# Expert stage of a transformer step: from split fp32r weights, one expert at a time, to plain fp32 weights with four experts in the column groups

### What does this kernel compute?

```python
# xn: 256 x 1024; w1, w3: 32 x 1024 x 512; w2: 32 x 512 x 1024; all fp32
grp  = argmax(xn @ w_group + b_group)                 # 1 of 4 groups
el   = (xn @ w_router + b_router)[that group]         # 8 experts in a group
wgt  = p_grp * softmax(top_k(el, 2))                  # two experts for a token
for each expert e, with xb the tokens that chose it:
    y[tokens] += wgt * ((silu(xb @ w1[e]) * (xb @ w3[e])) @ w2[e])
```

### Which lines change?

Each expert gets 32 places (`SLOTS` = 32) and its tokens' activations stay plain fp32. A batch is four experts. For each of 48 steps (8 batches, 6 steps: w1 in two halves, w3 in two, w2 in two) TensorE goes through 4 k-blocks, and in each through the four experts. Expert e's 32 token columns are the stationary, its weights stream as they landed, and the product goes to partitions 32e to 32e + 31 of one bank. That bank then holds all four experts' rows. ACT's and DVE's passes over the weights, the folds and the split of the hidden rows are gone. Hidden rows are turned by plain transposes (`turn_hidden`). The output rows keep their split, and one scatter serves four experts. The gathers cover eight experts at a time, in two banks in turn. Weights are loaded in the order of the steps, four halves for a step, and SP waits for `moe_steps`, which TensorE raises once a step. The branch for overfull experts is rewritten for the same ring order.

```diff
-SLOTS = 64
+SLOTS = 32
+STEPS = 6
+PICKS = 2 * BATCH * SLOTS
 ...
+        def moe_unit(b, step, e):
+            u = (STEPS * b + step) * BATCH + e
+            return MOE_AT + u // 2, u % 2
 ...
-            def portion(e, g, dst, stationary):
-                pe.wait_ge(S("w_hi"), turn_of[e, g] + 1)
+            def expert_step(b, step):
+                dst = bank[3 if step in (2, 3, 5) else 2]
+                if b and step in (0, 2):
+                    pe.wait_ge(S("out_lo"), 2 * b - 1 + step // 2)
+                if step == 0 and b % 2 == 0:
+                    pe.wait_ge(S("gath_read"), 2 * b + 4)
+                if step == 4:
+                    pe.wait_ge(S("hid_ready"), b + 1)
+                for e in range(BATCH):
+                    half_ready(pe, *moe_unit(b, step, e))
                 for k in range(4):
-                    nc.tensor.matmul(dst, lhsT=stationary(k), rhs=hi_of(e, g)[:, k, :],
-                                     start=k == 0 and g in (0, 2, 4, 5), stop=False)
-                wait_lo(pe, e, g)
-                for k in range(4):
-                    mm = nc.tensor.matmul(dst, lhsT=stationary(k), rhs=portion_of(slot_lo, e, g)[:, k, :], start=False,
-                                          stop=k == 3 and g in (1, 3, 4, 5))
-                mm.then_inc(S("w13_used" if g < 4 else "w2_used"), 1)
+                    for e in range(BATCH):
+                        if step < 4:
+                            at = SLOTS * (BATCH * (b % 2) + e)
+                            lhsT = gathered[:, b // 2 % 2, 4 * (step % 2) + k, at:at + SLOTS]
+                        else:
+                            lhsT = hid[:, P * k + SLOTS * e:P * k + SLOTS * e + SLOTS]
+                        mm = nc.tensor.matmul(dst[SLOTS * e:SLOTS * e + SLOTS, :], lhsT=lhsT,
+                                              rhs=moe_weights(step, e)[:, k, :], start=k == 0 and step in (0, 2, 4, 5),
+                                              stop=k == 3 and step in (1, 3, 4, 5))
+                mm.then_inc(S("moe_steps"), 1)
 ...
+            def turn_hidden(b, v, out, ready, turned):
+                pe.wait_ge(S("turned_pick"), b + 1)
+                pe.wait_ge(S(ready), b + 1)
+                for f in range(FT):
+                    mm = nc.tensor.transpose(out[:, P * f:P * f + P], v[:, P * f:P * f + P], ident[:, :])
+                mm.then_inc(S(turned), 1)
 ...
+                for pair in range(4):
+                    gather(0, pair)
+                for b in range(BATCHES):
+                    expert_step(b, 0)
+                    turn_pick(b)
+                    expert_step(b, 1)
+                    expert_step(b, 2)
+                    turn_hidden(b, a1, turn_bank, "a1_ready", "a1_turned")
+                    expert_step(b, 3)
+                    if b:
+                        for half in range(2):
+                            scatter(b - 1, half)
+                    turn_hidden(b, a3, more_bank, "a3_ready", "a3_turned")
+                    expert_step(b, 4)
+                    if b // 2 + 1 < BATCHES // 2:
+                        for x in range(2):
+                            gather(b // 2 + 1, 2 * (b % 2) + x)
+                    expert_step(b, 5)
+                for half in range(2):
+                    scatter(BATCHES - 1, half)
 ...
+            for b in range(BATCHES):                      # SP
+                for step in range(STEPS):
+                    src = w[("w1", "w3", "w2")[step // 2]]
+                    for e in range(BATCH):
+                        n, x = moe_unit(b, step, e)
+                        if n - RING in spent_at:
+                            sp.wait_ge(S("tile_done"), spent_at[n - RING])
+                        else:
+                            sp.wait_ge(S("moe_steps"), STEPS * b + step - 2)
 ...
```

More of the change, by code:

```diff
@@ L294, in build, with pick_of @@
         gain_row = scratch(B0 + 4096, D)
[L296 to L325, removed]
+        def pick_of(b, t):
+            return pick[:, b // 2, t, P * (b % 2):P * (b % 2) + P]
         p_tok = scratch(M0 + 2560, TT, 256)
@@ L1025, in _, with gather @@
             phases["routed"] = phases["pe"]
-            def gather(g, k):
+            turn_bank, more_bank = bank[0], bank[1]
+            def gather(g, pair):
                 pe.wait_ge(S("pick_ready"), g + 1)
                 if g:
[L1033 to L1037, removed]
-                mm.then_inc(S("gathered"), 1)
@@ L1051, in hidden @@
[L1051 to L1077, removed]
+                    pe.wait_ge(S("silu_ready"), 2 * g - 1)
+                elif pair >= 2:
+                    pe.wait_ge(S("gath_read"), pair - 1)
+                b = more_bank if pair % 2 else turn_bank
+                for x in range(2):
+                    for n, xp in enumerate((xn_hi, xn_lo)):
+                        for t in range(TT):
+                            k = 2 * pair + x
+                            mm = nc.tensor.matmul(b[:, T * x:T * x + T], lhsT=xp[:, t, P * k:P * k + P],
+                                                  rhs=pick[:, g, t, :], start=n == 0 and t == 0,
+                                                  stop=n == 1 and t == TT - 1)
@@ new lines, in turn_pick @@
+            def turn_pick(b):
+                pe.wait_ge(S("gath_read"), 4 * (b // 2 + 1) if b % 2 == 0 else min(4 * (b // 2 + 1) + 2, 2 * BATCHES))
+                for t in range(TT):
+                    nc.tensor.transpose(turn_bank[:, P * t:P * t + P], pick_of(b, t).bitcast(F32), ident[:, :])
+                for t in range(TT):
+                    mm = nc.tensor.matmul(more_bank[:, 0:BATCH], lhsT=pick_of(b, t).bitcast(F32),
+                                          rhs=gatew[:, t, BATCH * b:BATCH * b + BATCH], start=t == 0, stop=t == TT - 1)
+                mm.then_inc(S("pick_turned"), 1)
@@ L1078, in scatter @@
+            def turn_hidden(b, v, out, ready, turned):
[4 more added lines that the diff above has]
+                mm.then_inc(S(turned), 1)
+            def scatter(b, half):
+                pe.wait_ge(S("out_lo"), 2 * b + half + 1)
+                for t in range(TT):
                     for op in (out_hi, out_lo):
[L1079 to L1081 removed]
+                        mm = nc.tensor.matmul(bank[4 + 2 * t + half][:, :], lhsT=pickT[:, b % 2, t, :],
+                                              rhs=op[:, 512 * half:512 * half + 512], start=b == 0 and op is out_hi,
+                                              stop=b == BATCHES - 1 and op is out_lo, skip_group_check=True)
@@ L1082, in scatter @@
                 mm.then_inc(S("scattered"), 1)
[L1084 to L1091, removed]
@@ new lines, in _, with gather_out, pick_out @@
+            turn_bank, more_bank = bank[0], bank[1]
+            def gather_out(g, pair):
+                act.wait_ge(S("gathered"), 4 * g + pair + 1)
+                nc.scalar.copy(gathered[:, g % 2, 2 * pair:2 * pair + 2, :].rearrange("p k n -> p (k n)"),
+                               (more_bank if pair % 2 else turn_bank)[:, :]).then_inc(S("gath_read"), 1)
+            def pick_out(b):
+                act.wait_ge(S("pick_turned"), b + 1)
+                nc.scalar.copy(pickT[:, b % 2, :, :].rearrange("p t s -> p (t s)"), turn_bank[:, 0:2 * P])
+                for e in range(BATCH):
+                    rows = slice(SLOTS * e, SLOTS * e + SLOTS)
+                    ins = nc.scalar.copy(row_w[rows, b % 2:b % 2 + 1], more_bank[rows, e:e + 1])
+                ins.then_inc(S("turned_pick"), 1)
@@ L2196, in _ @@
+            with dve.If(over < 1):
+                for g in range(1, BATCHES // 2):
+                    one_hots(g)
+                for b in range(BATCHES):
+                    hid_product(b)
+                    for half in range(2):
+                        rows_lo(b, half)
+                dve.wait_ge(S("scattered"), 2 * BATCHES)
                 for c in range(4):
```

341 lines of the change are left out of this document (102 added, 239 removed).

### What did one profiled run look like?

The page is one execution under the profiler, slowest core; times in us unless marked ns, Lnnn a source line. Parts: engine busy times, 40 slices in busy tenths (PEclk is TensorE's granted clock), DMA queues, the critical chain, the costliest instruction groups (busy, mean ns, idle before and its releaser), DMA issues. The chain is left out here.

```text
span 2040.7 us, 29427 instructions
## 1 busy us (share of the span) xinstructions
PE 1934.7 (95%) x11449; PEld 1661.2 (81%) x11449; DVE 1381.1 (68%) x1837; ACT 1164.5 (57%) x1850; POOL 5.5 (0%) x25
## 2 busy tenths in 40 slices
PE   7999799999999998999898999998999999999997
PEld 6988488888888885489765869998999998888886
DVE  3672489999999996326342336998888885666665
ACT  3452289999999995334242324443577764455444
POOL 1000000000000000000000000000000000000000
PEclk9999799999999999899699989998999999999999
DMA  8433289999999997334113013554543345555553
GB/s 329 166 124 127 93 326 396 382 378 371 375 376 381 376 399 255 136 124 165 62 42 124 10 53 102 184 183 147 182 135 135 133 137 185 196 191 192 195 195 135
DMA packets 84960, 418.32 MB, mean 205 GB/s; under 512 B 14091, under 2 KB 16592, under 8 KB 51930
## 3 DMA queue, kind: packets, MB, share of 16 engines
q1 hardware_dynamic: 74592, 406.98, 54.1%
q10 hardware_dynamic: 10234, 9.48, 1.6%
HBM read 415.36 MB, written 1.06 MB: 204 GB/s over the span
## 5 line engine op out<-in xcount | busy, mean ns | idle before, releaser
L2150 DVE TENSOR_TENSOR slot_lo<-arena,w_hi 128x2048 fp32r<-128x2048 f32 x192 | 433.6, 2286 | 23.9 <-ACT w_hi L1590 22.5
L2508 DVE TENSOR_TENSOR tab_lo<-arena,tab_hi 128x1024 fp32r<-128x1024 f32 x256 | 312.3, 1224 | 122.9 <-ACT tab_hi L1929 120.9
L1590 ACT CAST w_hi<-arena 128x2048 fp32r<-128x2048 f32 x192 | 363.1, 1916 | 6.8 <-PE bank L1047 6.7
L1929 ACT CAST tab_hi<-arena 128x1024 fp32r<-128x1024 f32 x256 | 267.6, 1046 | 0.2
L1473 PE MATMUL bank<-x_hi,tab_lo 128*128 128x256 f32 x1024 | 144.9, 285 | 7.9 <-DVE tab_lo L2508 7.9
L1963 ACT CAST e_hi<-arena 128x256 fp32r<-128x256 f32 x128 | 52.0, 407 | 174.9 <-PE bank L1506 174.2
L1473 PE MATMUL bank<-x_hi,tab_hi 128*128 128x256 f32 x1024 | 148.4, 288 | 2.0 <-ACT tab_hi L1929 2.0
L1043 PE MATMUL bank<-w_hi,gathP 128*128 128x512 f32 x512 | 138.7, 393 | 5.4 <-ACT gathP L1611 5.4
L1936 ACT ACTIVATE arena<-bank 128x256 f32<-128x256 f32 (+16 forms) x128 | 43.8, 342 | 175.3 <-PE bank L1473 175.3
L1473 PE MATMUL bank<-nT_lo,tab_hi 128*128 128x256 f32 x1024 | 143.0, 281 | 0.0
L1506 PE MATMUL bank<-tab_hi,e_hi 128*128 128x512 f32 x512 | 137.6, 391 | 1.8 <-DVE arena L2547 1.8
(11 more groups left out here) (402 smaller groups left out, 3203.4 us busy)
## 6 DMA issues: line engine op xcount, KB each, us to landing
arena<-in_w_dram SPq DMA_DIRECT2D x192, 1024.0 KB, 7.5
arena<-in_peer_down_dram SPq DMA_DIRECT2D x128, 512.0 KB, 3.3
arena<-in_peer_up_dram SPq DMA_DIRECT2D x128, 512.0 KB, 3.3
arena<-in_packed_later_dram SPq DMA_DIRECT2D x36, 1024.0 KB, 7.1
arena<-in_packed_first_dram SPq DMA_DIRECT2D x28, 1024.0 KB, 7.3
arena<-in_packed_later_dram SPq DMA_DIRECT2D x2, 816.0 KB, 11.3
arena<-in_packed_later_dram SPq DMA_DIRECT2D x2, 768.0 KB, 8.5
h<-in_x_dram ACTq DMA_DIRECT2D x1, 1024.0 KB, 5.4
```

The lines of the kernel that those rows point to most:

```text
L1590: nc.scalar.copy(hi_of(e, g), portion_of(slot, e, g)).then_inc(S("w_hi"), 1)
L1929: nc.scalar.copy(tab_hi[n % HI][:, :], tab[n % PR]).then_inc(S("table_hi"), 1)
L2150: nc.vector.tensor_tensor(portion_of(slot_lo, e, g), portion_of(slot, e, g), hi_of(e, g).bitcast(F32), ALU.subtract).then_inc(S("w_lo"), 1)
L2508: nc.vector.tensor_tensor(tab_lo[n % PR][:, :], tab[n % PR], tab_hi[n % HI][:, :].bitcast(F32), ALU.subtract).then_inc(S("table_lo"), 1)
```

### How fast was the old version?

| what | us |
|---|---|
| median of 3 runs | 2045.43 |
| lowest and highest of them | 2041.5, 2047.73 |
| profiled execution, first to last instruction (span) | 2040.7 |
| of it, TensorE busy | 1934.7 |
| DVE busy | 1381.1 |
| ACT busy | 1164.5 |

### Faster or slower?

Faster: a run takes 3.3% less time than it did.

The changed kernel takes **1976.99 us** (median of 4 runs, 1975.66 to 1977.64) against 2043.47 us for the kernel before (4 runs, 2041.45 to 2047.73). The ratio is 0.9671, 95% interval 0.9655 to 0.9686: 3.3% faster. The forecast was 1977. The profiled execution took 1977.64 us with a span of 1975.9 and a granted clock of 0.917; before, the span was 2040.7.

The account below looks back on a forecast made before the run. TensorE was taken to bound the expert stage; with loads as the new bound, it ends at 727, not 796.2: 69 us off span 2040.7 gives 1972, plus 4.7 is 1976, rounded to 1977. Range 1962 to 1995, with rivals to 2030.

Parts of the forecast that it names:

- TensorE sets the pace before, transfers follow: Expert stage, kernel before: TensorE is the bound and loads pass at its rate of consumption, 374 GB/s in a middle window.
- The removed passes count only through TensorE: Expert stage: dropping 192 ACT roundings and 192 DVE subtractions, 1.92 and 2.29 us each, helps only through TensorE.
- A step: 32 records, 3.4 to 13.8 us, taken as 6.9: TensorE's time per expert step: 3.4 us with four column groups at once, 13.8 serial, twofold overlap assumed.
- That threshold: Step time above which TensorE, not the loads, decides the stage: (59.9 - 5.3) / 6 = 9.1 us.
- Transfers become the bound at 420 GB/s: Changed expert stage: a batch's 25.2 MB take 59.9 us, 10.0 us a step, more than TensorE needs.
- The ends: Stage start and end: first matmul 262.1, first slot 266.5, last weights 718, last step 5 us, addition to h 727.
- SP's waits down to a few us on average: Sign expected in the changed profile: SP waits for TensorE only a few us each, two steps still queued.
- The projection just in time, a microsecond or two: Behind the stage: loads done at 730.5, projection's matmuls at 733; a miss costs a microsecond or two.
- What follows the stage repeats unchanged, and the run lies 4.7 us above the span: After the stage: 1240 us repeat unchanged; the 2045.4 median lies 4.7 above the span, so span 1972 gives 1976.
- the two rules weighed there: Skill pages against the change: three column tiles give 2.38 times, 5.8 us a step; 358 GB/s limit, 527 us of loads.

Follow-up runs that it names:

- e_before_half: Kernel before with half of each expert weight portion loaded and used twice, element work and matmuls kept: 2045.92 us, ratio 0.9991.
- e_passes: Changed kernel with 24 ACT copies and 22 DVE subtractions per batch put back as work without a use: 1981.51 us, ratio 0.9684.
- e_pairs: Changed kernel with experts 0 and 1 interleaved over the four k-blocks, then experts 2 and 3: 1979.13 us, ratio 0.9663.
- e_single: Changed kernel with a step's loops swapped, one expert's four k-blocks in a row, then the next expert's: 1985.95 us, ratio 0.9702.
- e_serial: Changed kernel, one expert after another in each step, TensorE waiting for an expert's last matmul before the next expert's: 2233.6 us, ratio 1.0917.
- e_depth1: Changed kernel with SP waiting until the load before has landed, one 1 MiB load under way: 2488.43 us, ratio 1.2163.
- e_depth3: Changed kernel with SP waiting for the landing three loads back, three 1 MiB loads under way: 1979.14 us, ratio 0.9677.

### Why was the prediction right, step by step?

- *TensorE sets the pace before, transfers follow.* Right: `e_before_half` shows that the bytes don't set it, the waits say that it was TensorE and not DVE or ACT.
- *The removed passes count only through TensorE.* Right for the changed kernel: `e_passes` has them back and keeps 421 GB/s. For the kernel before it is argued, not shown.
- *A step: 32 records, 3.4 to 13.8 us, taken as 6.9.* The bounds held, the value was mis-sized: 3.64 us at the full clock, up to 6.6 with part of it at the half. It didn't matter, as everything up to 9.1 us was said to be hidden in the middle of the stage, and at its ends the sum took 4.4 and 5 us. That threshold is the best borne out of all terms: `e_pairs` at 5.4 to 8.3 us lost nothing that can be told, `e_single` at 8.8 us kept 421 GB/s and lost 9 us, mostly at the two ends, and `e_serial` at 14.7 us lost the whole gain.
- *Transfers become the bound at 420 GB/s.* 421 or 422 in each window. The reason stood only on one window of 40 us in the earlier trace rows (280 to 320 us, so not quite the stage's first, as I called it); `e_depth1` to `e_depth3` give it: a rate of 374 to 381 goes with 2.7 loads under way, 420 needs three.
- *The ends.* First expert matmul at 262.1: 260.97. First slot back at 266.5: 264.67. Last weights at 718: their step begins at 717.91. Last step 5 us: 5.87. Addition at 727: 726.61, so 69.6 us gained against 69. Some of this is luck: from the first slot to the last step it took 453.2 us and not 451.5, and the earlier start made up for it. The kernel before ranges over 6 us, so a median that meets 1977 to the tenth is luck too.
- *SP's waits down to a few us on average.* Wrong: 383.1 us in 45, 8.5 each. I had the queue stay full and forgot that a full queue leaves SP nothing to do until a step is used.
- *The projection just in time, a microsecond or two.* It begins 7.0 us after the addition against 6.3, but waits for ACT's copy behind TensorE's transposes, not for a load.
- *What follows the stage repeats unchanged, and the run lies 4.7 us above the span.* Two small misses that cancel, as both come from the same execution. From the addition to the end it took 1244.5 us before and 1249.3 after, and the execution lies 1.7 us above the span, not 4.7: the profiled execution of before was a short one, and its distance to the median wasn't overhead. So the span was 1975.9 instead of 1972. Of the difference, 4.1 us are in one group, the 64 small matmuls of the peer scores, before and after:

```profile
L1458 PE MATMUL bank<-arena 64*128 64x128 f32 x64 | 6.4, 278 | 1.5 <-DVEq L479 1.5
```

```profile
L1436 PE MATMUL bank<-arena 64*128 64x128 f32 x64 | 10.5, 390 | 1.5 <-DVEq L458 1.5
```

with the windows around them, before and after:

```profile
1234.00:1243.00 9.00, 6.68 (x66) 6.52 (x67) 0.33 (x1) 5.97 (x8) 0.00 (x0) 1.00 0.01 2
```

```profile
1168.00:1181.00 13.00, 11.04 (x67) 10.77 (x68) 0.70 (x1) 6.01 (x7) 0.00 (x0) 0.56 0.00 1
```

  The granted clock was 1.00 in the one and 0.56 in the other. It isn't the change's doing: `e_before_half`, the old kernel's order with fewer bytes, has the same group at 10.4 us. Why it was fast in that one execution is open.

Of the two rules weighed there: the Trainium skill's page "TensorE: Matmul & The Clock Gate", in "Part 3: Packing small matmuls — row/col tiling", gives 2.38 times for three column tiles, an estimated 5.8 us a step. Here four in plain fp32 gave 3.8 times (13.8 us of streaming in `e_serial` against 3.64), and the weight loads stayed hidden although all four groups share the rows: 32 loads inside the same 3.64 us. So the measurement decides against the second half of that rule here. The limit of about 358 GB/s for a core in the Trainium skill's page "DMA: Bandwidth & Descriptors", "Specifications", which that row gets by dividing a memory stack's rate between two cores, did not bind either: 421 GB/s over the stage.

### What carries over to other kernels?

Work out the threshold first: the time that the loads of one step take, less what TensorE does beside it. Below it, how well TensorE's work packs counts only at the stage's two ends (9 us in `e_single`), and beyond it in every step (257 us in `e_serial`). Divide the time from issue to landing by the time of one load, and read a rate of transfers beside it: with fewer than three loads of 1 MiB under way the rate tells of the consumer or the issue, not of what the DMA engines can do, although their busy share was 0.97 at 374 GB/s. Once the bytes are the bound, look for stretches ahead of the stage where the DMA engines are idle and the space is free: 4 MiB moved there gave the full 10 us.

### What did the runs show of the hardware that I had not expected?

- Matmuls to different column groups need not be interleaved by the program: with one expert's eight records after another's, a step of 32 took 8.8 us, not 13.8, as later ones began ahead of earlier ones of a busy group. With two experts interleaved it took 5.4 us, and only with all four 3.6.
- Four column groups of plain fp32 with 512 columns each, each with its own moving operand, stream with hardly a loss: 32 records in 3.64 us, where eight sets at 0.43 us are 3.4.
- With one load of 1 MiB under way the core gets 198 GB/s, with two 306, with three 420. And DVE at 87% and ACT at 82% beside them take nothing from 421.
- The same 64 small matmuls took 6.4 us in the profiled execution of the kernel before, at a granted clock of 1.00, and 10.4 to 10.5 us in the eleven others, at 0.56 in the changed kernel's; so 4 us in spans of otherwise like kernels need no cause in the change.
